# Opening a diffusion-layer kernel by groups of four token tiles, with half of the normalising on GpSimd and the prompt tiles transposed inside attention

### What does this kernel compute?

```python
mod = silu(cond) @ w_mod + b_mod
shift, scale, gate = split(mod, 3)
h = layernorm(x, eps) * (1 + scale) + shift          # context tokens and latent tokens have their own cond
qa, ka, va, za, qr, kr, vr, zr = split(h @ w_in)
# latent path: rotary on qa, ka; keys = [cached context keys, ka]; values = [cached values, va]
oa = (softmax(q1 k1^T / 8) - lam * softmax(q2 k2^T / 8)) @ v
oa = rmsnorm(oa) * g * silu(za)
orr = two-directional chunkwise retention(qr, kr, vr)
m = sigmoid(gate_a) * (oa @ w_pa) + sigmoid(gate_r) * (orr @ w_pr)
y = layernorm(alpha * x + gate * (m @ w_out))
```

### What was edited?

The tiles are taken in groups of four ("quads") in the order 1, 2, 3, 4, 0, so that the prompt tiles come last; their transposes and their modulation (`x` units) become units of head 0 inside attention. Six more tiles (8 to 13) are held where three blocks of modulation weights lie, and are loaded once the modulation's matmuls are through (`mod_mm`); tiles 14 and 15, and the prompt tiles after them, wait for the transposes of the first two quads. A block is now 512 tokens wide and is written by the engine that `BLOCK_ENGINE` names. GpSimd finds roots by pairs of tiles and normalises eight of the tiles (`POOL_NORMS`) itself. Ten units come before attention instead of seven. The cached keys become the last step of a group instead of its first, their load and the load of head 1's weights are issued later, and so are `gate_bc`, its scaling and the small constants of the retention decay.

```diff
 
     st = Arena(nc, at_E, p2.cur)
-    t.XT = [st.alloc(f"XT{i}", [128, D]) for i in range(3)]
     sx = Arena(nc, at_QD, at_QD + 12 * KB)
-    t.XT += [sx.alloc(f"XT{i}", [128, D]) for i in range(3, 6)]
     sg = Arena(nc, at_gate, at_gate + 8 * KB)
-    t.XT += [sg.alloc(f"XT{i}", [128, D]) for i in range(6, 8)]
+    t.XT = [(sg if i in (3, 7) else st if i > 3 else sx).alloc(f"XT{i}", [128, D]) for i in range(NX)]
     sw = Arena(nc, at_oagT, at_oagT + 24 * KB)
     t.wm = [sw.alloc(f"wm{i}", [128, 8, 512], BF16) for i in range(3)]
     t.wm.append(Arena(nc, TOP - 8 * KB, TOP).alloc("wm3", [128, 8, 512], BF16))
+    sw = Arena(nc, at_oagT, at_oagT + 24 * KB)
+    t.XT += [sw.alloc(f"XT{i}", [128, D]) for i in range(NX, 14)] + t.XT[4:6] + t.XT[0:4]
...
+QUADS = (1, 2, 3, 4, 0)
+BLOCK_ENGINE = ("ADADAAAA", "AAAAAAAA", "AADAADDA", "AAADDADA")
+START_UNITS = (("v", 1), ("qr", 1), ("kr", 1), ("z", 1), ("kr", 2), ("v", 2), ("qr", 2), ("kr", 3), ("v", 3), ("kr", 4))
+POOL_NORMS = (0, 3, 5, 6, 9, 11, 13, 14)
+
...
 def sp_start(nc, d, t, s):
     sp = nc.sync
-    ld = (s.x_ld0, s.x_ld1, s.x_ld2, s.x_ld3, s.x_ld4, s.x_ld5, s.x_ld6, s.x_ld7)
     sp.dma_start(out=t.condT, in_=d.condT).then_inc(s.cond_ld, 16)
     sp.dma_start(out=t.ident, in_=d.ident).then_inc(s.id_ld, 16)
     for g in range(20):
-        if g == 2:
-            sp.wait_ge(s.wm_ld0, 16)
-        if g == 4:
-            sp.wait_ge(s.wm_ld2, 16)
+        if g == 8:
             sp.dma_start(out=t.ropeC[:, 0:1024], in_=d.ropeC[:, 0:1024]).then_inc(s.rope_ld0, 16)
             sp.dma_start(out=t.ropeS[:, 0:1024], in_=d.ropeS[:, 0:1024]).then_inc(s.rope_ld0, 16)
-        if g == 12:
+            sp.wait_ge(s.mod_mm, 1)
+        if g == 14:
             sp.dma_start(out=t.ropeC[:, 1024:2048], in_=d.ropeC[:, 1024:2048]).then_inc(s.rope_ld1, 16)
             sp.dma_start(out=t.ropeS[:, 1024:2048], in_=d.ropeS[:, 1024:2048]).then_inc(s.rope_ld1, 16)
-        if g >= NX:
-            sp.wait_ge(s.x_tr, 4 * ((g - NX) // 2 + 1))
-        sp.dma_start(out=t.XT[g % NX], in_=d.xs[g * 128:(g + 1) * 128, :]).then_inc(ld[g % NX], 16)
-    sp.wait_ge(s.x_tr, 40)
+            sp.wait_ge(s.x_tr, 16)
+        row = QUADS[g // 4] * 512 + g % 4 * 128
+        sp.dma_start(out=t.XT[g], in_=d.xs[row:row + 128, :]).then_inc(x_ld(s, g), 16)
+    sp.wait_ge(s.u_pe, U2[0, "x", 7] + 1)
     sp.dma_start(out=t.gate_bc, in_=d.bgrow).then_inc(s.row_ld, 16)
...
+    root(nc, t, s, 0)
+    pool_norm(nc, t, s, 0)
+    root(nc, t, s, 1)
+    pool_norm(nc, t, s, 3)
+    root(nc, t, s, 2)
+    pool_norm(nc, t, s, 5)
+    root(nc, t, s, 3)
+    pool_norm(nc, t, s, 6)
+    rope(nc, t, s, 0, "qr", 1)
+    root(nc, t, s, 4)
+    pool_norm(nc, t, s, 9)
+    root(nc, t, s, 5)
+    pool_norm(nc, t, s, 11)
+    rope(nc, t, s, 0, "kr", 1)
+    root(nc, t, s, 6)
+    pool_norm(nc, t, s, 13)
+    root(nc, t, s, 7)
+    pool_norm(nc, t, s, 14)
     pool.dma_start(out=t.ckT, in_=d.ckT.rearrange("h p j -> p h j")).then_inc(s.ck_ld, 16)
     for j in range(2):
         pool.dma_start(out=t.cvb[:, j, :, 0:128],
                        in_=d.cv[j * 128:(j + 1) * 128, :].rearrange("p (h v) -> p h v", h=8)).then_inc(s.cv_ld, 16)
-    for p in range(10):
-        for g in (2 * p + 4, 2 * p + 5):
-            if g < 20:
-                root(g)
-        if p == 5:
-            load_wa(nc, d, t, s, 1)
-        for kind, a in units_behind(p):
-            if kind in ("qr", "kr"):
-                rope(nc, t, s, 0, kind, a)
+    root(nc, t, s, 8)
+    rope(nc, t, s, 0, "kr", 2)
+    rope(nc, t, s, 0, "qr", 2)
+    rope(nc, t, s, 0, "kr", 3)
+    root(nc, t, s, 9)
+    rope(nc, t, s, 0, "kr", 4)
+    load_wa(nc, d, t, s, 1)
...
+def root(nc, t, s, p):
+
+    pool = nc.gpsimd
+    u = p % (NX // 2)
+    pool.wait_ge(s.ln_stat, 6 * p + 6)
+    if p >= NX // 2:
+        wait_norms(pool, s, 2 * p + 1 - NX)
+    pool.tensor_tensor(out=t.rsl2[u], in0=t.var2[u], in1=t.epsm, op=ALU.add).then_inc(s.ln_rs, 1)
+    pool.wait_ge(s.ln_rs, 4 * p + 1)
+    pool.tensor_tensor(out=t.rsl2[u], in0=t.rsl2[u], in1=t.mhalf2, op=ALU.pow).then_inc(s.ln_rs, 1)
+    pool.wait_ge(s.ln_rs, 4 * p + 2)
+    pool.tensor_tensor(out=t.nbl2[u], in0=t.mean2[u], in1=t.rsl2[u], op=ALU.mult).then_inc(s.ln_rs, 1)
+    pool.wait_ge(s.ln_rs, 4 * p + 3)
+    pool.tensor_tensor(out=t.nbl2[u], in0=t.zero2, in1=t.nbl2[u], op=ALU.subtract).then_inc(s.ln_rs, 1)
...
+    norm(nc, t, s, 1)
+    norm(nc, t, s, 2)
     act.wait_ge(s.modT, 2)
+    act_blocks(nc, t, s, 0)
+    norm(nc, t, s, 4)
+    norm(nc, t, s, 7)
+    act_blocks(nc, t, s, 1)
+    norm(nc, t, s, 8)
+    silu_tanh(nc, t, s, 0, 1)
+    norm(nc, t, s, 10)
+    act_blocks(nc, t, s, 2)
+    norm(nc, t, s, 12)
+    norm(nc, t, s, 15)
+    act_blocks(nc, t, s, 3)
+    norm(nc, t, s, 16)
+    norm(nc, t, s, 17)
...
+def norm(nc, t, s, g):
+
+    u = g % NX
+    nc.scalar.wait_ge(s.ln_rs, 4 * (g // 2) + 4)
+    nc.scalar.activation(out=t.XT[g], in_=t.XT[g], func=AF.Identity, scale=t.rsl[u], bias=t.nbl[u]).then_inc(s.xn_a, 1)
+
+
+def pool_norm(nc, t, s, g):
+
+    u = g % NX
+    nc.gpsimd.wait_ge(s.ln_rs, 4 * (g // 2) + 4)
+    nc.gpsimd.tensor_scalar(out=t.XT[g], in0=t.XT[g], scalar1=t.rsl[u], scalar2=t.nbl[u], op0=ALU.mult,
+                            op1=ALU.add).then_inc(s.xn_p, 1)
+
+def act_blocks(nc, t, s, q):
+
+    act = nc.scalar
+    for kt in range(8):
+        if BLOCK_ENGINE[q][kt] == "A":
+            act.wait_ge(s.x_tr, 8 * q + kt + 1)
+            act.activation(out=hcols(t, kt, QUADS[q] * 512, 512), in_=t.PS[:, (8 * q + kt) % 6, :], func=AF.Identity,
+                           scale=t.scale1T[:, kt, 1:2], bias=t.shiftT[:, kt, 1:2]).then_inc(s.hT_a, 1)
+
+
+def dve_blocks(nc, t, s, q):
+
+    dve = nc.vector
+    for kt in range(8):
+        if BLOCK_ENGINE[q][kt] == "D":
+            dve.wait_ge(s.x_tr, 8 * q + kt + 1)
+            dve.tensor_scalar(out=hcols(t, kt, QUADS[q] * 512, 512), in0=t.PS[:, (8 * q + kt) % 6, :],
+                              scalar1=t.scale1T[:, kt, 1:2], scalar2=t.shiftT[:, kt, 1:2],
+                              op0=ALU.mult, op1=ALU.add).then_inc(s.hT_d, 1)
...
+    def block(q, kt, pair):
+
+        n = 8 * q + kt
+        if n >= 6 and pair == 0:
+            wait_block(pe, s, (n - 6) // 8, (n - 6) % 8)
+        for i in (2 * pair, 2 * pair + 1):
+            ins = pe.transpose(t.PS[:, n % 6, i * 128:(i + 1) * 128], t.XT[4 * q + i][:, kt * 128:(kt + 1) * 128], t.ident)
+        if pair:
+            ins.then_inc(s.x_tr, 1)
+
+    def pairs(q, pair):
+        wait_norms(pe, s, 4 * q + 2 * pair + 1)
+        for kt in range(6):
+            block(q, kt, pair)
+
+    def blocks(q):
+        for pair in range(2):
+            pairs(q, pair)
+
+    def rest(q):
+        for kt in (6, 7):
+            block(q, kt, 0)
+            block(q, kt, 1)
+
+    def unit(kind, a):
+        wait_quad(pe, s, QUADS.index(a))
+        for x in range(PARTS):
+            unit_part(nc, t, s, 0, kind, a, x)
 
     pe.wait_ge(s.id_ld, 16)
-    for k in range(4):
-        turn(0, k)
     pe.wait_ge(s.sil, 3)
     for j in range(16):
         if j % 4 == 0:
@@ -549,19 +663,28 @@
         for kt in range(8):
             ins = pe.matmul(t.PS[:, 6, 2 * j:2 * j + 2], lhsT=t.wm[j // 4][:, kt, j % 4 * 128:(j % 4 + 1) * 128],
                             rhs=t.silT[:, kt, :], start=(kt == 0), stop=(kt == 7))
-        if j in (7, 11):
-            turn(1, j // 4 - 1)
     ins.then_inc(s.mod_mm, 1)
-    for k in (2, 3):
-        turn(1, k)
-    for p in range(2, 10):
-        for k in range(4):
-            turn(p, k)
-        for kind, a in units_behind(p):
-            pe.wait_ge(s.hT_a, len(ACT_BLOCKS) * 2 * (a + 1))
-            pe.wait_ge(s.hT_d, len(DVE_BLOCKS) * 2 * (a + 1))
-            for x in range(PARTS):
-                unit_part(nc, t, s, 0, kind, a, x)
+    blocks(0)
+    rest(0)
+    pe.wait_ge(s.wa_ld0, 16)
+    unit("v", 1)
+    unit("qr", 1)
+    pairs(1, 0)
+    unit("kr", 1)
+    pairs(1, 1)
+    rest(1)
+    unit("z", 1)
+    pairs(2, 0)
+    unit("kr", 2)
+    unit("v", 2)
+    pairs(2, 1)
+    rest(2)
+    unit("qr", 2)
+    blocks(3)
+    rest(3)
+    unit("kr", 3)
+    unit("v", 3)
+    unit("kr", 4)
 
 
 def dve_start(nc, d, t, s):
...
-    for p in range(10):
-        ci = 0 if p < 2 else 1
-        dve.wait_ge(s.x_tr, 4 * p + 4)
-        for kt in DVE_BLOCKS:
-            dve.tensor_scalar(out=hcols(t, kt, p * 256, 256), in0=t.PS[:, pair_bank(p, 3), kt % 2 * 256:kt % 2 * 256 + 256],
-                              scalar1=t.scale1T[:, kt, ci:ci + 1], scalar2=t.shiftT[:, kt, ci:ci + 1],
-                              op0=ALU.mult, op1=ALU.add).then_inc(s.hT_d, 1)
-        for g in (2 * p + 4, 2 * p + 5):
-            if g < 20:
-                stats(g)
-        for kind, a in units_behind(p):
-            unit_read(nc, t, s, 0, kind, a)
+    dve_blocks(nc, t, s, 0)
+    for g in range(4, 8):
+        stats(nc, t, s, g)
+    unit_read(nc, t, s, 0, "v", 1)
```

(137 more changed lines are left out.)

91 lines of the change are left out of this document (28 added, 63 removed).

### Where does the old version spend its time?

How to read it: one execution, slowest core, us unless ns; L and a number is a source line. 1 busy time by engine, 2 the same in 40 slices (tenths; PEclk the granted TensorE clock), 3 DMA queues, 4 the chain that set the end, 5 groups by cost and what they waited for, 6 DMA issues and landing times.

```text
span 1072.4 us, 26708 instructions; the slowest of 8 cores (1065.1 to 1072.4 us)
## 1 busy us (share of the span) xinstructions
PE 952.3 (89%) x9360; PEld 639.9 (60%) x9360; DVE 573.5 (53%) x1497; ACT 550.8 (51%) x830; POOL 363.8 (34%) x519
## 2 busy tenths in 40 slices
PE   1256898998989999898999989999999899999995
PEld 1245556666666666566666678888888444444462
DVE  1266447456564745656465446566665421225788
ACT  1188585765656566565656646666666511111110
POOL 2236224143331513423253012222222187622332
PEclk9999999999999999999999999999999899999998
DMA  9995130030300303030061402222254055789963
GB/s 171 209 281 104 60 52 10 12 51 2 60 2 24 39 12 50 2 60 3 22 80 15 68 2 36 36 36 37 36 75 125 6 93 104 112 180 154 171 188 140
DMA packets 58176, 78.25 MB, mean 73 GB/s; under 512 B 5568, under 2 KB 48320, under 8 KB 57792
## 3 DMA queue, kind: packets, MB, share of 16 engines
q0 software_dynamic: 42640, 38.80, 27.1%
q1 hardware_dynamic: 13536, 37.30, 10.3%
q10 hardware_dynamic: 1872, 0.44, 0.3%
HBM read 103.80 MB, written 11.53 MB: 108 GB/s over the span
## 4 chain that ended last, share of the span: by engine, by line
PE 69%; DVE 11%; DMA 7%; issue 7%; ACT 3%; POOL 1%; DVEq 0%; SPq 0%; ACTq 0%; POOLq 0%
PE PS L1549 14%; PE PS L855 12%; PE PS L1234 11%; PE PS L789 10%; PE PS L834 6%; PE PS L786 4%; PE PS L1257 4%; DMA s_wm<-w_mod 3%; PE PS L1595 3%; DMA s_XT<-xs 3%; DVE s_on L1082 2%; DMA s_WG<-wg 1%; DVE s_rs L1023 1%; ACT s_onr L1364 1%; DVE s_r L1024 1%
## 5 line engine op out<-in xcount | busy, mean ns | idle before, releaser
L912 ACT ACTIVATE s_E<-PS 128x1024 bf16<-128x1024 f32 x304 | 298.5, 1021 | 177.8 <-PE PS L834 169.4
L855 PE MATMUL PS<-s_vS,s_E 128*128 128x129 bf16 x2176 | 171.1, 221 | 3.9 <-DVE s_oa L1053 3.9
L855 PEld LDWEIGHTS PS<-s_vS,s_E 128*128 128x128 bf16 x2176 | 133.9, 98 | 56.9 <-issue 36.7
L789 PE MATMUL PS<-s_hTa,s_WA 128*128 128x512 bf16 x576 | 153.3, 378 | 0.5 <-ACT s_hTa L512 0.5
L1135 POOL TENSOR_TENSOR s_ss<-s_ss,s_eps 128x2 f32<-128x2 f32 x48 | 10.0, 209 | 260.4 <-DVE s_o L1057 260.4
L1549 PE MATMUL PS<-s_hTa,s_WG 128*128 128x512 bf16 (+1 forms) x416 | 92.0, 376 | 5.1 <-DVE s_innT L1425 2.9
L834 PE MATMUL PS<-s_qT,s_kT 64*128 64x256 bf16 x1088 | 87.4, 272 | 3.9 <-ACT s_E L912 3.9
L1234 PE MATMUL PS<-s_WR,s_hTa 128*128 128x256 bf16 x768 | 89.9, 273 | 1.1 <-DVEq L374 1.1
L1561 ACT ACTIVATE s_ta<-PS,s_bgTh 128x512 f32<-128x512 f32 (+1 forms) x26 | 17.0, 654 | 139.4 <-PE PS L1549 135.3
L1234 PEld LDWEIGHTS PS<-s_WR,s_hTa 128*128 128x128 bf16 x768 | 73.7, 98 | 9.0 <-issue 1.2
L1105 POOL TENSOR_TENSOR s_rs<-s_rs,s_ropeS 128x512 f32<-128x512 f32 x48 | 60.8, 1267 | 35.8 <-DVE s_rs L1023 35.8
(11 more groups left out here) (182 smaller groups left out, 1744.6 us busy)
## 6 DMA issues: line engine op xcount, KB each, us to landing
s_WG<-wg POOLq DMA_DIRECT2D x16, 1024.0 KB, 11.0
s_XT<-xs SPq DMA_DIRECT2D x20, 512.0 KB, 12.9
s_WA<-wa POOLq DMA_DIRECT2D x8, 1024.0 KB, 12.1
s_WR<-wr POOLq DMA_DIRECT2D x8, 768.0 KB, 7.6
s_X<-xs SPq DMA_DIRECT2D x12, 512.0 KB, 6.9
y<-s_Z SPq DMA_DIRECT2D x11, 512.0 KB, 5.4
s_wm<-w_mod POOLq DMA_DIRECT2D x5, 1024.0 KB, 28.7
s_Z<-w_out SPq DMA_DIRECT2D x8, 512.0 KB, 4.0
```

The source lines that it names most:

```text
L789: ins = pe.matmul(PS[:, b, :], lhsT=W[:, x, c0:c0 + 128], rhs=hcols(t, x, a * 512, 512), start=(x == 0), stop=(x == 7))
L855: ins = pe.matmul(PS[:, 4 + qt, m * 256:m * 256 + 129], lhsT=E[:, m, j, qt * 128:(qt + 1) * 128], rhs=vap, start=(kp == 0 and j == 0 and m ...
L912: act.activation(out=t.E[gs % 3], in_=PS[:, b:b + 2, :].rearrange("p m (j q) -> p m j q", j=2), func=AF.Exp, scale=0.125).then_inc(s.ex, 1)
```

### How long did it take before?

| | |
|---|---|
| median of three runs | 1073.92 us |
| the profiled execution, its own time | 1073.47 us |
| its span, the slowest core | 1072.4 us (all cores 1065.1 to 1072.4) |
| granted TensorE clock by core | 0.966 to 0.990 |
| TensorE matmul busy | 952.3 us, 89% of the span |
| VectorE, ScalarE, GpSimd busy | 573.5, 550.8, 363.8 us |
| chain that ended last | TensorE 69%, VectorE 11%, DMA 7%, issue 7%, ScalarE 3%, GpSimd 1% |
| DMA moved | 78.25 MB, 73 GB/s in the mean |

### Faster or slower?

New time over old: 0.9978, so close to no change.

The changed kernel takes 1071.89 us (median of 12 runs) against 1075.14 us for the kernel before (12 runs, interleaved with it): a ratio of 0.9978, 95% interval 0.9968 to 0.9988, so about 2.4 us less. The forecast was 8 us less. Two more comparisons of the same two kernels, on other chips, gave 0.9990 (0.9977 to 1.0004) and 0.9974 (0.9960 to 0.9988). The profiled execution took 1072.81 us, with a span of 1071.8 on its slowest core and 1062.4 to 1071.8 over all cores; the granted clock was 0.984 to 0.989 by core.

A forecast was written before the change was run, and what follows sets the result against it. The prediction took chains of loads and short steps, then GpSimd, to bound the opening, and TensorE to bound attention behind it. Its terms: 1074 - 7 (earlier start) - 1.9 (TensorE work) + 1 (stalls) = 1066 us, range 1054 to 1078.

The forecast's parts named there:

- the modulation: In the opening: comes some 6 us later, since eight tiles instead of four share the DMA with its weights.
- Two groups of four tiles: In the opening: two quads transposed at 76 us, after which tiles 14 and 15 are issued.
- Tiles 14 and 15: Late in the opening: issued once two quads are transposed, landing near 82 us.
- Roots and norms: Late in the opening: those of tiles 14 and 15 end near 91 us.
- attention's first scores: End of the opening: at about 100 us, after the last quad's transposes, blocks and three units.
- the step that GpSimd limits the rest of the opening: After GpSimd's last norm: four rotations of 2.55 us each; root of tiles 18 and 19 near 105, ScalarE waiting.
- The lead: Start of attention: runs in earnest from about 105 us instead of 112, 7 us earlier.
- The 29.9 us given for TensorE's work in the opening: From near 66 us: 96 transposes at 1.91 us per sixteen, ten units at 1.89; TensorE has enough time.
- the term for stalls inside attention: Inside attention: 1 us of the gain taken off for stalls.
- 1.9 us gained by three projection units less and 32 transposes of the prompt more: TensorE inside attention: three units less save 5.7 us, 32 transposes more cost 3.8.
- The strongest way to the other side: Opening: slow GpSimd norms delay last norms, rotations and prompt root by 15 us, giving 1081; no separate chance given.

### Why was the prediction right and wrong?

The forecast was 1066 us, 8 us less; measured were 2.4 us less (ratio 0.9978, 0.9968 to 0.9988), so the verdict within 2%, the direction and the range (1054 to 1078) held, and the size did not.

Most steps of the opening were near. On core 0, the modulation was put 6 us later and came 5.6 later (last matmuls at 52.57 us against 47.00). Two groups of four tiles were put transposed at 76 us, and they were at 72.5. Tiles 14 and 15 were to land near 82; they landed at 77.5 and 78.9, but VectorE, which had other work in its queue, began on their statistics only at 81.8. Here two errors cancelled by luck, an early landing and a wait for VectorE that the forecast did not have. Roots and norms were to end near 91, and GpSimd's last norm ended at 88.4; attention's first scores were put at about 100, and they came at 99.3. Over the eight cores attention began 10.0 us earlier in the mean.

Wrong was the step that GpSimd limits the rest of the opening. One of its norms takes 1.20 us where ScalarE's take 1.24, its last root ended at 102.5 us and not near 105, and ScalarE waited 0.84 us for it. VectorE was the busier one, with 22.2 of the 25 us from 75 to 100 us. The lead (how much earlier a step of attention begins than before, in the mean of the eight cores) was 8.7 us when step 8 of the 304 began, where 7 were forecast: this erred by 1.7 us, towards too little. The 29.9 us given for TensorE's work in the opening, 96 transposes and ten units, add up to 30.4; the forecast time does not use them.

The step that failed is the term for stalls inside attention: "I take 1 us off for stalls there", beside 1.9 us gained by three projection units less and 32 transposes of the prompt more. The work was nearly right: over steps 0 to 56 attention got 6.9 us longer in the mean of the cores (104.1 against 97.2), made of 6.3 us more of idle TensorE and 2.1 us more lost to a lower granted clock, which leaves 1.5 us less work. So the stalls were 8.4 us and not 1, in a term for which the forecast gave no working. Another 1.0 us went between steps 56 and 66; there the scaling of `gate_bc`, 1.9 us on ScalarE, stands now. It was at step 14 before, and steps 14 to 20 became 1.7 us shorter; that its move makes either difference was not isolated. The lead was 10.0 us at the first scores, 3.1 at step 56 and 2.1 at step 100.

The main cause that was found is the order in VectorE's queue in steps 8 to 14, which took 16.5 us instead of 9.8 in the mean of the cores. There VectorE writes three blocks of the prompt, then come nine small operations of the retention decay (2.3 us) and the end of a group of queries (1.9 us), then the next block. The units have two PSUM banks, so TensorE waited 3.95 us for VectorE to write a block and free one, and afterwards the granted clock was 0.50, the level of 1.2 GHz. On core 0 it was so for all of 124 to 132 us, longer than on any other core; in the mean of the cores 2.3 us of these six steps were lost to the clock. The Trainium skill, "TensorE: Matmul & The Clock Gate", section "What's actually happening", calls the throttled clock the default and has activity release it; the traces agree, with 0.50 after a wait of 3.95 us and 1.00 on all cores with one series moved, where the same wait was 2.05. The length of the wait alone does not settle it: with both series moved, the same wait of 2.05 us left the clock at 1.00 on all cores of one chip and on six of eight of another.

This cause was shown by experiment. With that one series of nine operations put three steps later and nothing else altered, the wait was 2.05 us on all cores, the clock stayed at 1.00 in these steps, the six steps took 12.6 us against 16.3 (1.7 of these 3.7 us came back in the next six steps), and the cores were done 2.6 us sooner in the mean (1064.12 against 1066.75 on the same chip, medians 1069.07 and 1071.45). With VectorE's second series and ScalarE's part of the decay moved as well they were done 3.75 us sooner (median 1068.70). So the series and the clock behind its wait make up more than half of what these steps lost (3.7 of 6.5 us), and about half of the 5.6 us by which the forecast was off; 2.8 us against the kernel before stay in these steps, among them a wait of 2.05 us behind the end of the group.

The strongest way to the other side, in the forecast, was a GpSimd norm of several times ScalarE's time. It did not come about: 1.20 us for 1024 elements in each of 128 partitions. The Trainium skill, "GPSIMD Engine Reference", section "Engine selection", has GpSimd about twice as slow for operations with two inputs and near line rate for one; the trace agrees for two inputs: a rotation's pass over 128 x 512 elements took GpSimd 1.27 us, and VectorE 0.67 for its own (with one input in PSUM). The norm, with one input tile, took GpSimd 1.17 ns for each element of a partition. With all norms on ScalarE the first scores came 2.9 us later, and cores at a comparable clock took 3.1 us more (1070.2 against 1067.1, on two chips), so this half of the change paid.

Taking the prompt out of the opening paid little. With the prompt's blocks put back in front of attention the kernel took 1073.95 us, the first scores came 12.4 us later, and attention to step 56 was 11.3 us shorter (92.8 against 104.1). So nearly all that putting the prompt off brings at the first scores is paid again inside attention: 8.3 us by stalls (4.0 of idle TensorE, 4.3 of clock) and 3.0 by the work itself.

What stays open: the transposes of the prompt come in clusters, and that has a share as well. Issued one at a time, with the series where it was, they left steps 8 to 14 at 12.5 us and the mean of the cores at 1063.9, as low as with both series moved (1063.7 on the same chip). With both alterations together steps 8 to 14 took 11.4 us, but steps 14 to 38 took 42.6 instead of 36.3, and 0.9 us of the mean of the cores was all that was left. Why they do not add was seen only in part (two waits of 2.38 and 2.09 us on core 0, a clock that fell behind each, and units done later). The 1.7 us lost at the border of the heads (steps 38 to 46) go with a different placing of the units there and waits on VectorE; no run took that apart.
